# Attention of a hybrid decoder trunk in phases of two heads, one division at its end, and small extra products on TensorE

## The chip, the cores and the metric

The kernel runs on the eight cores of one Trainium2 chip (two dies of four cores), the same program on each. No core talks to another: each takes all the weights and computes 64 of the 512 output tokens. The metric is the time on the device, in microseconds (us), of the slowest core. The engines of a core have these names here: PE is TensorE's matmul, PEld its weight load, DVE is VectorE, ACT is ScalarE, POOL is GpSimd, SP is the engine that issues the transfers from memory. TensorE's clock has two levels, 1.2 and 2.4 GHz, and the profile prints what was granted as a share of the upper one (0.50 or 1.00).

## What is computed

Two layers over a sequence of 512 tokens of width 1024. What matters of the reference (layer 0, its attention part, and layer 1's convolution):

```python
def dilated_group_attention(q, k, v, rate, n_back):       # for (window, rate) = (128,1) (512,4) (2048,16)
    scores = jnp.einsum('brnqhd,brnkhd->brnhqk', qb, kk) * (dh ** -0.5)      # 8 heads of 64
    scores = jnp.where(mask[None, None, :, None], scores, NEG_INF)
    lse = jax.nn.logsumexp(scores, axis=-1)
    out = jnp.einsum('brnhqk,brnkhd->brnqhd', jnp.exp(scores - lse[..., None]), vv)
    ...
def mixer_ab(h, ...):                                     # A: gated MLP, B: attention, three groups
    wts = jax.nn.softmax(jnp.stack(lses), axis=0)
    b_out = jnp.sum(wts[..., None] * jnp.stack(outs), axis=0)
    return jnp.concatenate([a_out, b_out], axis=-1) @ w_out
def mixer_cd(h, ...):                                     # C: convolution of 31 taps, D: short one
    c = causal_depthwise_conv(c, conv_c_w) + conv_c_b
    c = jax.nn.silu(layer_norm(c, c_ln_g, c_ln_b))
    return jnp.concatenate([c, d], axis=-1) @ w_out
```

The three groups of a head are one softmax in the kernel: its scores are 512 columns, 256 near keys (window 128), then 128 keys for each of the two strided groups, which are computed in four residue classes of 32 query slots. Each layer ends with a SwiGLU block of width 2816.

## The kernel before

The weights, 115 MB in float32, stream through SBUF in chunks of 1 MB or 0.75 MB. The SP queue issues them in the order of use (`chunk`, L528 is its `load`), into a ring and some further slots; each issue waits until the chunk that lay in its slot is used up (`used`). So SP runs ahead of the products by some twenty chunks at most, and an issue behind a waiting one waits too.

TensorE has one program written out by hand:

1. `WARM_UP` = 21 products of zeros, 64x64x64 (L1028), while the first data are on their way.
2. The projections of layer 0: `project_first`, then `row_norms` (sums of squares, eight products with one column), then `project_half` for each tile (L872 to L874, three products each, on operands that ACT and DVE split into two parts). Near the end of the last projection block the scores of heads 0 and 1 are computed.
3. The attention loop over the heads `hd` = 0 to 7. `turn_probs(hd)` transposes the exponentials (four 128x128 transposes, L888). `scores(hd + 2)` multiplies queries by keys: one near product over 256 columns (L989), then eight class products of 32x128 (L993). An even head lies on partitions 0 to 63, an odd one on 64 to 127. `weigh(hd - 1)` multiplies the transposed exponentials by the values: two near products (L1002) and eight class products (L1007). All operands are float32, and each such product is two instructions in the trace, so L989 has x2 for one head. Into the loop are put the first own rows of the output projection (`row_own`, L1048).
4. Beside it DVE takes the masked scores and their maximum (L1498, L1499), ACT the exponential (L767), which gives the sum too, and the copy of the transposed tile out of PSUM (L762). There are two tiles of each kind (`sm`, `pT`, two PSUM banks for scores), so head `hd + 2` reuses what head `hd` had. `heads_out(e)` divides four heads at a time by their sums, after heads 3 and 7 (L1483, L1485); two transposes each (`TR_B`, `turn_b`) and two copies by ACT (`concat`, signalled as `cat_ready`) make the operand of the last four rows.
5. The rest of the output projection for the 64 own tokens (`row_own`, L1048) and the 32 halo tokens before them (`row_halo`, L1055); `last_halo_rows` has the transpose of the new residual (`turn_x`) in its middle, and its last product signals `rows_done`. Behind it come the products of the feed-forward block, then layer 1.
6. In layer 1 the convolution runs on DVE and POOL while TensorE ends the projections (`columns_of`, with `turn_y` before its last half); then TensorE waits for `conv_done`, takes the mean (`average`, L1292), waits for the squares (`csq_ready`), takes the variance (L1292 again) and goes on with the output projection `cd_out` (L1261), whose last four row blocks need `c_out` from ACT.

The feed-forward block of layer 1 follows, and two additions and two transfers of the result.

Of the kernel before, what the change touches and what calls it, by code (L numbers as in the profile page):

```python
# [25 lines left out]
ALU = mybir.AluOpType  # L26
# [4 lines left out]
P = 128  # L31
T = 512
OWN = 64
# [99 lines left out]
WARM_UP = 21  # L133
# [106 lines left out]
def build(nc, w_all, xT_d, xres_d, vecs_d, mats_d, qkg_d, rope_d, rows_d, sguw_d, wmask_d, amask_d, out):  # L240
    with ExitStack() as ctx:
# [431 lines left out]
        def _(act):  # L673
# [91 lines left out]
            for hd in range(HEADS):  # L765
# [3 lines left out]
                if hd >= 1:  # L769
                    prob_copy(hd - 1)  # L770
            prob_copy(HEADS - 1)
# [94 lines left out]
        def _(pe):  # L866
# [116 lines left out]
            def scores(hd):  # L983
# [5 lines left out]
                pe.matmul(ps[:, bank, 0:N0], qT[hr, 0, p, :], kT0[hr, p, :], start=True, stop=True)  # L989
                for g, kT in ((1, kT1), (2, kT2)):  # L990
# [6 lines left out]
            def weigh(hd):  # L997
# [3 lines left out]
                for a in range(2):  # L1001
                    pe.matmul(ps[:, PV[hd // 4], hc], pieces[:, a, :], v0[:, a, hc], start=(a == 0), stop=False,  # L1002
                              skip_group_check=True)
                for g, v in ((1, v1), (2, v2)):
                    for r in range(CLASSES):
                        sl = slice(SLOT * r, SLOT * r + SLOT)
                        ins = pe.matmul(ps[sl, PV[hd // 4], hc], pieces[:, 1 + g, sl], v[:, r, hc], start=False, stop=(g == 2),  # L1007
# [24 lines left out]
            for s, (t, half) in enumerate(STEPS):  # L1032
# [26 lines left out]
            def turn_b():  # L1059
                turn(TR_B + 1, b_nat[:, 2 * P:4 * P], P, (b_ready, 2))  # L1060
# [40 lines left out]
            for hd in range(HEADS):  # L1101
# [22 lines left out]
            turn_b()  # L1124
# [5 lines left out]
            last_halo_rows(C_OUT, range(2, KD), OUT[1], cat_a, TR_X1, 0)  # L1130
# [137 lines left out]
            def turn_y():  # L1268
                turn(TR_Y, h[:, 1, 0:3 * P], P, (y_ready, 1))
# [88 lines left out]
        def _(v):  # L1358
# [120 lines left out]
            def heads_out(e):  # L1479
# [297 lines left out]
```

## Time and profile before

| | |
|---|---|
| time, median of 3 runs | 408.02 us (407.81 to 408.03) |
| profiled execution: time | 408.59 us |
| its span on core 0, the slowest | 406.8 us |
| spans of the other cores | 402.8 to 404.8 us |
| PE busy | 392.3 us (96% of the span), 2874 instructions |
| DVE, ACT, POOL busy | 153.8, 116.1, 69.1 us |
| weights read | 115.25 MB from memory, 284 GB/s over the span |

The profile divides the span into stages by the lines of the code: the projections run from 10 to 172 us, the attention and its output projection from 173 to 205, the feed-forward block of layer 0 to 298, layer 1's mixer to 341, its feed-forward block to 402.5. A busy PE is not one at its peak, since matmuls overlap; it is the step from one row's start to the next row's that tells the rate. 1.79 us of the profiled execution's time (408.59 - 406.8) lie outside core 0's span.

### The profile page before, as it was taken

The numbers are of one execution on the slowest core, as the hardware profiler recorded it, in microseconds if no ns is written. First come the engines' busy times: TensorE is split into PE (matmuls) and PEld (weight loads), VectorE is DVE, ScalarE is ACT, GpSimd is POOL, SyncE is SP. The second block draws the span as 40 slices with busy tenths as digits, with TensorE's granted clock in tenths as the row PEclk, the third lists the DMA queues.
The fourth block names the chain that finished last, engine by engine and source line by source line (L and its number), as shares of the span: only waits on it lengthen the run. The fifth ranks groups of instructions, "written<-read, shape, count | busy, mean of one in ns | idle before, by whom it ended". The sixth has DMA issues, their size and how long they took to land.

```text
span 406.8 us, 6788 instructions; the slowest of 8 cores (402.8 to 406.8 us)
## 1 busy us (share of the span) xinstructions
PE 392.3 (96%) x2874; PEld 255.1 (63%) x2874; DVE 153.8 (38%) x337; ACT 116.1 (29%) x179; POOL 69.1 (17%) x89
## 2 busy tenths in 40 slices
PE   4999999999999999999999999999999879999995
PEld 4998689986799899846534334543367555333431
DVE  1777486777896881112121101000032762100000
ACT  3684742358622541164302010000012022010100
POOL 1003004462063663000000000000002950000000
PEclk9898999999999999999999999999999979999999
DMA  7999999739982255699598999999999999999991
GB/s 134 277 335 341 349 341 345 274 106 297 331 298 106 104 185 183 214 267 324 180 302 273 315 337 338 352 342 345 344 342 319 329 346 337 342 347 346 346 337 73
DMA packets 20094, 115.96 MB, mean 285 GB/s; under 512 B 2592, under 2 KB 3584, under 8 KB 8416
## 3 DMA queue, kind: packets, MB, share of 16 engines
q1 hardware_dynamic: 19776, 115.13, 85.3%
q8 instruction: 23, 0.38, 0.4%
q10 hardware_dynamic: 288, 0.39, 0.4%
q14 instruction: 7, 0.06, 0.0%
HBM read 115.25 MB, written 0.26 MB: 284 GB/s over the span
## 4 chain that ended last, share of the span: by engine, by line
PE 84%; DVE 6%; POOL 5%; DMA 2%; ACT 1%; issue 1%; SPq 0%; DVEq 0%; POOLq 0%; ACTq 0%
PE ps L1048 19%; PE ps L1261 16%; PE ps L872 10%; PE ps L874 9%; PE ps L873 9%; PE ps L1055 9%; PE ps L888 4%; POOL taps_pool L657 2%; DMA ring<-w_all 2%; POOL rot L630 1%; PE ps L989 1%; PE ps L993 1%; PE ps L1002 1%; DVE w_parts L1394 1%; DVE c_acc L1570 1%
## 5 line engine op out<-in xcount | busy, mean ns | idle before, releaser
L872 PE MATMUL ps<-w_parts,xg 128*128 128x512 f32 (+1 forms) x204 | 83.7, 410 | 0.0
L874 PE MATMUL ps<-w_parts,xg 128*128 128x512 f32 (+1 forms) x204 | 81.4, 399 | 0.0
L873 PE MATMUL ps<-w_parts,xg 128*128 128x512 f32 (+1 forms) x204 | 81.2, 398 | 0.0
L1394 DVE TENSOR_TENSOR w_parts<-ring,w_parts 128x1024 fp32r<-128x1024 f32 x40 | 50.7, 1287 | 17.2 <-ACT w_parts L677 16.4
L874 PEld LDWEIGHTS ps<-w_parts,xg 128*128 128x128 f32 (+1 forms) x204 | 52.2, 256 | 5.0
L873 PEld LDWEIGHTS ps<-w_parts,xg 128*128 128x128 f32 (+1 forms) x204 | 52.5, 257 | 4.6 <-issue 0.2
L872 PEld LDWEIGHTS ps<-w_parts,xg 128*128 128x128 f32 (+1 forms) x204 | 52.2, 256 | 4.8 <-issue 0.2
L677 ACT ACTIVATE w_parts<-ring 128x1024 fp32r<-128x1024 f32 x40 | 42.1, 1059 | 26.7 <-PE ps L874 26.5
L657 POOL TENSOR_TENSOR taps_pool<-cT,vecs 128x992 f32<-128x992 f32 x5 | 13.5, 2730 | 156.3 <-ACT cT L827 155.9
L1537 DVE SCALAR_TENSOR_TENSOR h<-ps,rstd,sil 128x256 f32<-128x256 f32 (+4 forms) x10 | 4.7, 513 | 56.4 <-PE ps L1048 49.8
L1048 PE MATMUL ps<-ring,x_turned 128*64 128x512 f32 (+2 forms) x120 | 22.9, 520 | 0.0
L1261 PE MATMUL ps<-ring,x3T 128*64 128x384 f32 (+1 forms) x96 | 18.8, 533 | 0.0
L628 POOL TENSOR_TENSOR kn<-kn,qkg 128x128 f32<-128x128 f32 (+1 forms) x13 | 8.9, 687 | 45.8 <-DVE kn L1411 45.3
L1048 PEld LDWEIGHTS ps<-ring,x_turned 128*64 128x64 f32 x120 | 8.0, 136 | 11.0 <-issue 9.9
L1048 PE MATMUL ps<-ring,hT 128*64 128x512 f32 x64 | 14.3, 595 | 0.0
L1633 DVE SCALAR_TENSOR_TENSOR h<-ps,rstd,sil 128x512 f32<-128x512 f32 (+1 forms) x3 | 2.1, 707 | 30.6 <-PE ps L1261 30.6
L726 ACT ACTIVATE sq<-ps 128x512 f32<-128x512 f32 (+1 forms) x13 | 7.7, 591 | 19.9 <-DVE kn L1411 10.5
L1048 PE MATMUL ps<-xg_raw,x_turned 128*64 128x256 f32 (+2 forms) x80 | 13.1, 460 | 0.0
L1498 DVE MEMSET gate_cell<- 128x1 f32 x8 | 0.5, 59 | 33.0 <-PE ps L993 33.0
L1511 DVE TENSOR_TENSOR x_own<-x_own,ps 128x512 f32<-128x512 f32 x2 | 1.4, 688 | 30.2 <-PE ps L1048 30.2
L1261 PEld LDWEIGHTS ps<-ring,x3T 128*64 128x64 f32 x96 | 6.6, 137 | 9.4 <-issue 9.2
L778 ACT ACTIVATE hT<-ps 128x512 f32<-128x512 f32 (+1 forms) x3 | 1.7, 562 | 37.5 <-PE ps L888 37.5
(230 smaller groups left out, 525.8 us busy)
## 6 DMA issues: line engine op xcount, KB each, us to landing
ring<-w_all SPq DMA_DIRECT2D x54, 1024.0 KB, 18.4
w_raw<-w_all SPq DMA_DIRECT2D x16, 1024.0 KB, 19.3
xg_raw<-w_all SPq DMA_DIRECT2D x12, 1024.0 KB, 19.3
ring<-w_all SPq DMA_DIRECT2D x10, 768.0 KB, 20.5
extra<-w_all SPq DMA_DIRECT2D x5, 1024.0 KB, 20.7
extra<-w_all SPq DMA_DIRECT2D x3, 768.0 KB, 6.5
xT<-xT_d SPq DMA_DIRECT2D x8, 256.0 KB, 9.1
ring<-w_all SPq DMA_DIRECT2D x8, 256.0 KB, 9.7
```

Of the source, the lines that this page charges most:

```text
L628: step(pool.tensor_tensor(x[:, :, 0:16], x[:, :, 0:16], gains, ALU.mult))
L657: pool.tensor_tensor(taps_pool[:, n % 2], *tap_products(i, OWN // 2 * e, OWN // 2), ALU.mult)\
L677: act.activation(part_of(0, u), raw_unit(u), ACT.Copy).then_inc(hi_ready, 1)
L726: act.activation(sq[0:n, i % 2, :], src, ACT.Square).then_inc(kq_squared, 1)
L872: pe.matmul(o, x_hi, hi, start=first, stop=False)
L873: pe.matmul(o, x_lo, hi, start=False, stop=False)
L874: return pe.matmul(o, x_hi, lo, start=False, stop=last)
L888: ins = pe.transpose(ps[:, tr_bank(n), i * rows_in:(i + 1) * rows_in], src[:, i * P:(i + 1) * P], ident[0:rows_in, 0:rows_in])
L1048: ins = pe.matmul(ps[OWN * e:OWN * e + OWN, bank, 0:n], x[:, HALO:Q], ws[e], start=first, stop=last, skip_group_check=True)
L1055: ins = pe.matmul(ps[SLOT * j:SLOT * j + SLOT, bank, at:at + n], x[:, 0:HALO], ws[j], start=first, stop=last, skip_group_check=True)
L1261: ins = pe.matmul(ps[OWN * e:OWN * e + OWN, bank, 0:n], x, ws[e], start=first, stop=last, skip_group_check=True)
L1394: v.tensor_tensor(part_of(1, u), raw_unit(u), part_of(0, u).bitcast(F32), ALU.subtract)\
```

## The change

- `WARM_UP` becomes 57.
- `busy(count)` is new: `count` products of the identity's first 64 columns by themselves, into a PSUM bank that nobody reads. There are 12 before `turn_y` (`BUSY_Y`), 15 before the wait for `conv_done` (`BUSY_C`), 6 before the wait for `csq_ready` (`BUSY_V`).
- The loop runs over pairs of heads: both turns, then `score_pair` (near scores of both, class scores of both), then near weighing of both and class weighing of both. Even heads' results lie in one PSUM bank, odd ones' in the other. ACT does two exponentials, then two copies.
- `heads_out` runs once, after all heads: one reciprocal, two multiplications. The rows 2 and 3 of the output projection, own and halo, leave the loop and the end, and stand around the transposes of the result; `last_halo_rows` has four rows instead of six.

```diff
-WARM_UP = 21
+WARM_UP = 57
+BUSY_Y, BUSY_C, BUSY_V = 12, 15, 6
@@ scalar
-                if hd >= 1:
+                if hd % 2 == 1:
                     prob_copy(hd - 1)
-            prob_copy(HEADS - 1)
+                    prob_copy(hd)
@@ tensor
+            def score_pair(hd):
+                near_scores(hd)
+                near_scores(hd + 1)
+                class_scores(hd)
+                class_scores(hd + 1)
...
-                    scores(0)
-                    scores(1)
+                    score_pair(0)
+
+            def busy(count):
+                for _ in range(count):
+                    pe.matmul(ps[0:OWN, STAT, OWN:2 * OWN], ident[:, 0:OWN], ident[:, 0:OWN], start=True, stop=True)
...
-            for hd in range(HEADS):
+            for hd in range(0, HEADS, 2):
...
-                elif hd < 3:
-                    pe.wait_ge(*raw_ready(C_OUT + 1))
-                    row_own(hd + 1, C_OUT, OUT[0], cat_a)
                 turn_probs(hd)
+                turn_probs(hd + 1)
                 if hd + 2 < HEADS:
-                    scores(hd + 2)
-                if hd == HEADS - 1:
-                    turn(TR_B, b_nat[:, 0:2 * P], P, (b_ready, 1))
-                if hd >= 1:
-                    weigh(hd - 1)
-            weigh(HEADS - 1)
+                    score_pair(hd + 2)
+                weigh_near(hd)
+                weigh_near(hd + 1)
+                weigh_classes(hd)
+                weigh_classes(hd + 1)
+
+            pe.wait_ge(*raw_ready(C_OUT + 1))
+            for r in (2, 3):
+                row_own(r, C_OUT, OUT[0], cat_a)
+            turn(TR_B, b_nat[:, 0:2 * P], P, (b_ready, 1))
+            turn_b()
+            for r in (2, 3):
+                ins = row_halo(r, C_OUT, OUT[1], cat_a)
+            ins.then_inc(chunk_done, 1)
...
-            last_halo_rows(C_OUT, range(2, KD), OUT[1], cat_a, TR_X1, 0)
+            last_halo_rows(C_OUT, range(4, KD), OUT[1], cat_a, TR_X1, 0)
...
             def turn_y():
+                busy(BUSY_Y)
                 turn(TR_Y, h[:, 1, 0:3 * P], P, (y_ready, 1))
...
+            busy(BUSY_C)
             pe.wait_ge(conv_done, 1)
             average(c_acc, 2).then_inc(mean_done, 1)
             turn(TR_GB, sil[:, 0, 0:2 * P], P, (gb_ready, 1))
 
+            busy(BUSY_V)
             pe.wait_ge(csq_ready, 1)
@@ vector
-            def heads_out(e):
+            def heads_out():
...
-                if hd == 6:
-                    heads_out(0)
-            heads_out(1)
+            heads_out()
```

TensorE in the middle of the attention loop, before (L888 turns a head, L989 and L993 are its scores, L1002 and L1007 its weighing; v0 holds the near values, v1 and v2 the classes'):

```order
L888 MATMUL ps<-ident,sm 128x128 x4
L989 MATMUL ps<-kT0,qT 128x256
L993 MATMUL ps<-kT12,qT 32x128 x8
L1002 MATMUL ps<-v0,pT 128x64 x2
L1007 MATMUL ps<-v1,pT 32x64 x4
L1007 MATMUL ps<-v2,pT 32x64 x4
```

and with the change (L889, L990, L999, L1015, L1024 are the same operations):

```order
L889 MATMUL ps<-ident,sm 128x128 x8
L990 MATMUL ps<-kT0,qT 128x256 x2
L999 MATMUL ps<-kT12,qT 32x128 x16
L1015 MATMUL ps<-v0,pT 128x64 x4
L1024 MATMUL ps<-v1,pT 32x64 x4
L1024 MATMUL ps<-v2,pT 32x64 x4
L1024 MATMUL ps<-v1,pT 32x64 x4
L1024 MATMUL ps<-v2,pT 32x64 x4
```

The five groups of one head have become five groups of two heads. TensorE at the end of the loop, before:

```order
L888 MATMUL ps<-ident,sm 128x128 x4
L888 MATMUL ps<-ident,kn 128x128 x2
L1002 MATMUL ps<-v,pT 128x64 x2
L1007 MATMUL ps<-v,pT 32x64 x8
L1002 MATMUL ps<-v,pT 128x64 x2
L1007 MATMUL ps<-v,pT 32x64 x8
L1048 MATMUL ps<-ring,kn 64x512 x2
L888 MATMUL ps<-ident,kn 128x128 x2
L1048 MATMUL ps<-ring,kn 64x512 x6
L1055 MATMUL ps<-ring,cat_a 32x256 x8
L1055 MATMUL ps<-ring,kn 32x256 x4
L888 MATMUL ps<-ident,x_own 128x128 x4
```

and with the change:

```order
L889 MATMUL ps<-ident,sm 128x128 x8
L1015 MATMUL ps<-v,pT 128x64 x4
L1024 MATMUL ps<-v,pT 32x64 x16
L1069 MATMUL ps<-ring,cat_a 64x512 x4
L889 MATMUL ps<-ident,kn 128x128 x4
L1076 MATMUL ps<-ring,cat_a 32x256 x8
L1069 MATMUL ps<-ring,kn 64x512 x8
L1076 MATMUL ps<-ring,kn 32x256 x12
L889 MATMUL ps<-ident,x_own 128x128 x4
L1076 MATMUL ps<-ring,kn 32x256 x4
```

The four transposes of the attention's result (`ident,kn`) stand together behind two own rows of A (`cat_a`), and the halo rows 2 and 3 behind them. TensorE around the convolution, with the change (L1318 is `average`, L1286 `cd_out`):

```order
L1069 MATMUL ps<-ring,x_turned 64x256 x8
L1064 MATMUL ps<-ident 64x64 x12
L889 MATMUL ps<-ident,h 128x128 x3
L1069 MATMUL ps<-ring,x_turned 64x256 x8
L1064 MATMUL ps<-ident 64x64 x15
L1318 MATMUL ps<-c_acc,mats 128x64 x4
L889 MATMUL ps<-ident,sil 128x128 x2
L1064 MATMUL ps<-ident 64x64 x6
L1318 MATMUL ps<-c_sq,mats 128x64 x4
L1286 MATMUL ps<-ring,ccat 64x256 x28
```

Only the three rows of L1064 are new there; the others stand in the same order before.

## Rows read from the trace of the kernel before

**Rows 1.** Busy time by stage; PEclk, the granted clock, is third from last
```profile
9.70:13.00 3.30, 3.00 (x7) 2.52 (x8) 2.26 (x4) 2.42 (x5) 0.00 (x0) 0.50 1.03 358
37.00:40.40 3.40, 3.40 (x10) 2.20 (x9) 2.99 (x13) 1.04 (x2) 0.00 (x0) 0.50 1.00 333
330.60:337.30 6.70, 6.30 (x30) 4.29 (x32) 3.14 (x13) 2.83 (x6) 0.29 (x1) 0.50 1.01 352
```

**Rows 2.** Timeline, PE at the start: start, length, line, tiles, shapes, count
```profile
0.99 4.74 PE L1028 MATMUL ps<-st_t 128*64 128x64 f32 x42 [0.99 <-DVE st_t L1417]
10.00 2.07 PE L931 MATMUL ps<-w_parts,xg 128*128 128x512 f32 x4 [4.27 <-ACT w_parts L707]
...
13.36 1.10 PE L937 MATMUL ps<-w_parts,xg 128*128 128x512 f32 x4
14.30 0.40 PE L872 MATMUL ps<-w_parts,xg 128*128 128x512 f32 x1
```

**Rows 3.** Timeline, PE, from the scores of heads 0 and 1 to what follows
```profile
167.26 0.70 PE L989 MATMUL ps<-kT,qT 64*128 64x256 f32 x2
...
169.65 0.63 PE L872 MATMUL ps<-w_parts,xg 128*128 128x512 f32 x1
```

**Rows 4.** Timeline, attention loop: its first turn, then one head's cycle
```profile
176.50 0.66 PE L888 MATMUL ps<-ident,sm 128*128 128x128 f32 x4
...
185.77 0.66 PE L888 MATMUL ps<-ident,sm 128*128 128x128 f32 x4
...
186.36 0.70 PE L989 MATMUL ps<-kT,qT 64*128 64x256 f32 x2
...
186.98 0.64 PE L993 MATMUL ps<-kT,qT 64*32 64x128 f32 x16
...
187.55 0.66 PE L1002 MATMUL ps<-v,pT 128*128 128x64 f32 x4
...
187.82 0.69 DVE L1499 CUSTOM_DVE_ANT_0 sm<-ps,kn 128x512 f32<-128x512 f32 x1
...
188.50 0.66 PE L888 MATMUL ps<-ident,sm 128*128 128x128 f32 x4
...
189.18 0.19 ACT L767 ACTIVATION_READ_ACCUMULATOR sm<-sm,nmax 128x1 f32 x1
```

**Rows 5.** Timeline, PE behind the loop: own rows, then halo rows
```profile
197.82 1.08 PE L1048 MATMUL ps<-ring,kn 128*64 128x512 f32 x4
198.83 0.44 PE L888 MATMUL ps<-ident,kn 128*128 128x128 f32 x2
199.20 2.79 PE L1048 MATMUL ps<-ring,kn 128*64 128x512 f32 x12
201.92 1.07 PE L1055 MATMUL ps<-ring,cat_a 128*32 128x256 f32 x16
```

**Rows 6.** Timeline, PE around the convolution
```profile
324.81 0.55 PE L888 MATMUL ps<-ident,h 128*128 128x128 f32 x3 [1.36 <-DVE h L1537]
...
328.86 1.10 PE L1292 MATMUL ps<-c_acc,mats 128*128 128x64 f32 x8 [1.64 <-DVE c_acc L1587]
...
331.00 1.97 PE L1292 MATMUL ps<-c_sq,mats 128*128 128x64 f32 x8 [0.81 <-ACT c_sq L842]
```

**Rows 7.** The same stretch in the timeline of all engines
```profile
332.90 8.45 PE L1261 MATMUL ps<-ring,ccat 128*64 128x256 f32 x56
...
341.27 0.44 PE L888 MATMUL ps<-ident,x_own 128*128 128x128 f32 x2
```

**Rows 8.** Last transfer into w_raw (issue, landing), its products, an earlier issue by SP
```profile
L528 SPq DMA_DIRECT2D w_raw<-w_all x1: 3138/3138/3138, 362.9 to 362.9; - x1
...
DMA to landing us min/median/max: 34.4/34.4/34.4
```

**Rows 9.** Timeline: the products on that buffer, and SP's issue at 214.73 us
```profile
397.16 3.60 PE L1261 MATMUL ps<-w_raw,h1T 128*64 128x512 f32 x16
...
214.73 13.66 SPq L528 DMA_DIRECT2D ring<-w_all  x8
```

More of the change, by code:

```diff
@@ L981, in row_norms, with near_scores @@
                 ins.then_inc(stat_ready, 1)
-            def scores(hd):
+            def near_scores(hd):
                 p, r0 = hd // 2, HEAD * (hd % 2)
@@ L989, in scores, with class_scores @@
                 pe.matmul(ps[:, bank, 0:N0], qT[hr, 0, p, :], kT0[hr, p, :], start=True, stop=True)
+            def class_scores(hd):
+                p, r0 = hd // 2, HEAD * (hd % 2)
+                hr = slice(r0, r0 + HEAD)
+                bank = SCORE[hd % 2]
                 for g, kT in ((1, kT1), (2, kT2)):
@@ L995, in scores, with weigh_near @@
                 ins.then_inc(scores_done, 1)
-            def weigh(hd):
+            def score_pair(hd):
[3 more added lines that the diff above has]
+                class_scores(hd + 1)
+            def weigh_near(hd):
                 hc = slice(HEAD * hd, HEAD * hd + HEAD)
@@ L1001, in weigh, with weigh_classes @@
                 for a in range(2):
-                    pe.matmul(ps[:, PV[hd // 4], hc], pieces[:, a, :], v0[:, a, hc], start=(a == 0), stop=False,
+                    pe.matmul(ps[:, PV[hd % 2], hc], pieces[:, a, :], v0[:, a, hc], start=(a == 0), stop=False,
                               skip_group_check=True)
+            def weigh_classes(hd):
+                hc = slice(HEAD * hd, HEAD * hd + HEAD)
+                pieces = pT[:, hd % 2, :].rearrange("p (c q) -> p c q", c=4)
                 for g, v in ((1, v1), (2, v2)):
@@ L1006, in weigh @@
                         sl = slice(SLOT * r, SLOT * r + SLOT)
-                        ins = pe.matmul(ps[sl, PV[hd // 4], hc], pieces[:, 1 + g, sl], v[:, r, hc], start=False, stop=(g == 2),
+                        ins = pe.matmul(ps[sl, PV[hd % 2], hc], pieces[:, 1 + g, sl], v[:, r, hc], start=False, stop=(g == 2),
                                         skip_group_check=True)
@@ L1059, in turn_b @@
             def turn_b():
-                turn(TR_B + 1, b_nat[:, 2 * P:4 * P], P, (b_ready, 2))
+                turn(TR_B + 1, b_nat[:, 2 * P:4 * P], P, None)
             def some_columns(c, at, n):
@@ L1123, in _ @@
             row_own(4, C_OUT, OUT[0], cat_a)
-            turn_b()
             row_own(5, C_OUT, OUT[0], cat_a)
@@ L1477, in _ @@
                     ins.then_inc(gated, 1)
-            def heads_out(e):
-                hs, hc = slice(4 * e, 4 * e + 4), slice(4 * e * HEAD, (4 * e + 4) * HEAD)
-                v.wait_ge(exp_done, 4 * e + 4)
-                link(v.reciprocal(rden[:, hs], den[:, hs]))
-                v.wait_ge(pv_done, 4 * e + 4)
-                v.tensor_tensor(b_nat[:, hc].rearrange("p (h d) -> p h d", h=4),
-                                ps[:, PV[e], hc].rearrange("p (h d) -> p h d", h=4),
-                                rden[:, hs].unsqueeze(2).to_broadcast([P, 4, HEAD]), ALU.mult).then_inc(b_ready, 1)
+            def heads_out():
+                v.wait_ge(exp_done, HEADS)
+                link(v.reciprocal(rden[:], den[:]))
+                v.wait_ge(pv_done, HEADS)
+                for odd in range(2):
+                    ins = v.tensor_tensor(b_nat.rearrange("p (h o d) -> p o h d", h=4, o=2)[:, odd],
+                                          ps[:, PV[odd], :].rearrange("p (h o d) -> p o h d", h=4, o=2)[:, odd],
+                                          rden[:].rearrange("p (h o) -> p o h", o=2)[:, odd].unsqueeze(2)
+                                          .to_broadcast([P, 4, HEAD]), ALU.mult)
+                ins.then_inc(b_ready, 1)
             v.wait_ge(ident_loaded, 16)
```

## The prediction

> **What bounds the kernel now.** I read the busy time by stage first, then TensorE's timeline at the places of the change, then the transfers at the end. In the timeline the reader is to look at the step from one row's start to the next: almost everywhere TensorE's next group begins when the last one's instructions are through, whatever the other engines do. So the end is set by TensorE's program, and three things in it are not useful work at full speed: the stages in which its granted clock is 0.50, the lower of its two levels [rows 1]; the openings of its many short groups in the attention loop [rows 4]; and the waits around the convolution [rows 6]. The last view concerns what comes next: the weights' last transfers land only just before their products [rows 8, 9].
>
> **Start (WARM_UP).** Today 21 products take 4.74 us, 0.226 us each, and then TensorE waits 4.27 us for the first operand, at 10.00 [rows 2]. The clock is 0.50 from 9.7 to 13.0 [rows 1]: the eight projection products from 10.00 to 13.36 take 3.36 us, 0.42 each, while the four from 13.36 to 14.30 take 0.94, 0.235 each [rows 2]. Products that fill the wait until 10.00 should keep the clock up; the gain is 8 x (0.42 - 0.235) = 1.5 us. The 36 added products lie in the wait of 4.27 us, and cover holds only if all 57 are done in 9.0 us (0.99 to 10.00), 0.158 us each on average. No row shows such a product at full clock; the bounds are 0.226 and half of it, 0.113 us, so 12.9 and 6.4 us in all. I take a mixture, about 24 at the slow rate before the clock rises and 33 at the fast one, 5.4 + 3.7 = 9.1 us, and so no delay. At the upper bound the projections start 3.9 us late.
>
> The Trainium skill (TensorE: Matmul & The Clock Gate, LDWEIGHTS) puts a weight load at its columns over 1.2 GHz: 53 ns for 64 columns, twice for a float32 product of two instructions, 0.107 us as an estimate. By that page the 33 fast products would take 3.5 us in place of 3.7; the sum stays.
>
> **Attention: groups.** The groups between the rows of [rows 4] take 0.59 us (turn), 0.62 (near scores), 0.57 (class scores) and 0.95 (both weighings); a head is 188.50 - 185.77 = 2.73 us. A group pays an opening: four instructions of an own row take 1.01 us, twelve take 2.72 [rows 5], so four more cost 0.855 and the opening is 0.155 us. With two heads in a group the second head pays none. Both turns: 0.59 + 0.435 = 1.02 us. Both weighings: 0.95 + 0.64 = 1.59. The scores are the disputed part. The second head's operands lie on the other 64 partitions, and its first instruction might run beside the first head's last one. If so, the pair of near scores costs 0.62 + 0.31 = 0.93 us and that of class scores 0.57 + 0.31 = 0.88; if nothing overlaps, 1.24 and 0.99. I take the overlap: the pair shares no partitions, and nothing else is changed between its products. The nearest row speaks neither way: today the near scores of head 1 follow the class scores of head 0, of another shape, with no step saved (two heads from 167.26 to 169.65, 2.39 us [rows 3], twice 0.62 + 0.57).
>
> The Trainium skill (same page, Part 3: Packing small matmuls) says that matmuls on different row groups of the array run together, a few ns apart. Taken in full, the second head's scores would be nearly free. It is a rival below (full overlap), with its price from rows.
>
> **Attention: the new wait.** Fewer openings are not all gained, for the exponentials come in pairs too. From the start of a head's class scores to the end of its exponential it is 189.37 - 186.98 = 2.39 us [rows 4]. The second head of a pair comes later by a step of DVE, at least 0.69 us [rows 4], 0.88 with the clearing and reading around it (my estimate): 3.27 us. TensorE needs from there to its second turn 0.88 + 1.59 + 0.43 = 2.90. So it waits 0.37 us ahead of every second turn, and behind this wait on its queue stand the pair's scores, for which DVE and ACT wait in turn. The period of a pair is 3.27 + 0.59 + 0.93 = 4.79 us against 5.46 today (5.10 without overlap). The whole loop: 1.95 to the first class scores, two periods, 3.27 to the last turn, and 2.57 (turn, two copies by ACT, four weighings) to the end: 17.4 us. Today it is 197.82 - 176.50 = 21.3 [rows 4, 5], of which two own rows (2.0) and two transposes (0.4) only move; 18.9 remain. The gain is 1.5 us (0.6 without overlap). Scores of heads 0 and 1: 2.39 - 1.81 = 0.55 (0.15). Behind the loop the same products stand in three groups fewer, 0.4 us. The division now waits for all heads, about 1.1 us of DVE, and is covered by the own rows 2 and 3 (1.87 us); its transposes and ACT's copies are covered by the halo rows 2 and 3. In return only one halo row, not three, lies between `turn_x` and the product that needs its result, which by my count is just enough. Sum for attention: **2.4 us** (1.15 without overlap). With the start, TensorE comes to the feed-forward block **3.9 us** earlier.
>
> **Convolution (BUSY).** The waits are 1.36, 1.64 and 0.81 us [rows 6]; 12, 15 and 6 products at 0.113 take 1.36, 1.70 and 0.68. So they fill them and cost 0 to 0.1 us; at 0.226 they would cost 3.65. If the clock stays up, the second average takes 1.10 us in place of 1.97 [rows 6], and of the `cd_out` products from 332.90 on [rows 7] those until 337.3 lose half their time today [rows 1]: 2.2 us. Together 3.0 to 3.1; the wait for ACT's `c_out`, which moves with the average, takes 0.1. **3.0 us** for TensorE, 6.9 in all.
>
> **What is late next.** Today the last but one chunk lands at 362.9 + 34.4 = 397.3 [rows 8], and its products are the second half of those from 397.16, so they begin at 398.9 [rows 9]: 1.6 us to spare. With 34 us from issue to landing the transfers run without pause; their stream starts anew where SP had to wait for the first used chunks of the feed-forward block, at 214.73 [rows 9]. That point moves with TensorE, by 3.9 us; the gain of the convolution comes behind it and moves no transfer. So the end moves by 3.9 + 1.6 = 5.5 us, not by 6.9, and TensorE waits for the last chunks. In the profiled execution 408.59 becomes 403.1 us (span 401.3); the median 408.02 becomes **402.5 us**.
>
> **Rivals.**
> - *No overlap in the scores.* TensorE runs them one after the other, as the step in [rows 3] leaves possible. Attention gives 1.15, the end 1.5 + 1.15 + 1.6 = 4.25: 403.8 us. Chance 0.18.
> - *The transfers are not the bound.* If their stream gains from slots that come free earlier (chunk C_OUT + 1 is now released before the loop's output rows, not behind them), all 6.9 us arrive: 401.1 us. Against it: the wait of SP at 214.73 lies behind them. Chance 0.12.
> - *The other slow stretch goes as well.* From 37.0 to 40.4 the clock is 0.50 too, behind `row_norms` [rows 1]; the change doesn't touch it, but TensorE comes there earlier. Without it 1.7 us more: 400.8 us. Chance 0.12.
> - *Full overlap.* Each period loses another 0.31 us, 0.9 in all: 401.6 us. Chance 0.05.
> - *The clock falls at the convolution all the same.* Only the 3.9 us stay: 404.1 us. Chance 0.06.
> - *The extra products are slow, and so a delay.* Place: ahead of the first projection and of the three waits. Price: 3.9 + 3.65 us at 0.226 us each, with no gain of clock. Against it stands 2.4 of attention: 413.2 us, slower. It decides from 0.158 us per product at the start, and turns the sign where the delays exceed 2.4 us. For it: today's 21 products run at the slow rate to their end. Against it: in the projections the clock rose behind eight products. Chance 0.04.
> - *Gains and delays cancel*, within 0.2%. Chance 0.03.
>
> **How the numbers follow.** The forecast has a chance of 0.40, at 402.5 us. The rivals above 403 us and below 402 us lie between 400.8 and 404.1; with the unknown sizes of the wait (0.37 us a pair) and of the products, 400.2 to 404.8 holds 8 in 10. A measurement of this kernel can tell about 0.2% (0.8 us) from no change. Faster by more: 0.93; within: 0.03; slower: 0.04.
>
> **What would show it.** In the changed profile: the first projection product at 10.0 us with steps of 0.235 from there; near scores with x4 in a group of 0.93 us; a wait of TensorE of 0.3 to 0.4 us for `sm` from ACT at every second turn; the first product on `x_turned` 3.9 us earlier; no clock of 0.50 between 320 and 340; and at the very end waits of TensorE for the last transfers. It is wrong if TensorE's last groups still follow each other without a gap, if the extra products push the first projection or the averages, or if the scores of a pair take 2.2 us.

## The result, and the profile after

| | kernel before | changed kernel |
| --- | --- | --- |
| time, slowest core | 408.02 us (median of 4, 407.81 to 408.96) | 402.98 us (median of 4, 401.17 to 404.11) |
| ratio | | 0.9865, 95% interval 0.9838 to 0.9893 |
| profiled execution: time, span | 408.59, 406.8 us | 404.11, 402.2 us |

The forecast was 402.5 us in a range of 400.2 to 404.8. The time fits, but not by the sum that led to it: the term for attention was far too small, and the slowest core gave nearly all of it back in a stop that the kernel before doesn't have. In some executions of either kernel the cores of one die show a lower granted clock and take 10 to 60 us longer; no time below is of such an execution, and of their traces only cores and stretches that kept their clock are read.

The spans of all cores (span, mean granted clock of TensorE) say where to look:

```profile
core 0: 397.8 us, clock 1.000
core 1: 397.6 us, clock 0.994
core 2: 396.4 us, clock 1.000
core 3: 398.5 us, clock 0.994
core 4: 397.0 us, clock 0.996
core 5: 402.2 us, clock 0.987
core 6: 397.5 us, clock 0.995
core 7: 399.1 us, clock 1.000
```

Seven cores are 7.7 to 10.4 us below the slowest one of before (406.8); one, core 5, is 3 to 6 us behind the others. The metric is that one. In the other three executions of the changed kernel it is core 1 (401.9, clock 0.987), core 7 (399.4) and core 6 (400.4).

**Attention on a core whose clock holds.** Timeline of TensorE (PE) on core 0, two pairs of heads; columns: start, length, line, tiles, shapes, count, and in brackets the idle time ahead and what ended it. L889 is the turn, L990 and L999 the near and the class scores, L1015 and L1024 the weighing:

```profile
177.11 1.42 PE L889 MATMUL ps<-ident,sm 128*128 128x128 f32 x8
178.45 0.70 PE L990 MATMUL ps<-kT,qT 64*128 64x256 f32 x4
179.09 0.69 PE L999 MATMUL ps<-kT,qT 64*32 64x128 f32 x32
179.71 1.10 PE L1015 MATMUL ps<-v,pT 128*128 128x64 f32 x8
180.75 0.65 PE L1024 MATMUL ps<-v,pT 128*32 128x64 f32 x32
181.52 1.41 PE L889 MATMUL ps<-ident,sm 128*128 128x128 f32 x8
182.87 0.70 PE L990 MATMUL ps<-kT,qT 64*128 64x256 f32 x4
183.50 0.69 PE L999 MATMUL ps<-kT,qT 64*32 64x128 f32 x31
184.92 0.27 PE L999 MATMUL ps<-kT,qT 64*32 64x128 f32 x1 [0.74 <-issue]
```

Read it from start to start. A pair takes 181.52 - 177.11 = 4.41 us, against twice 2.73 before [rows 4]. The near scores of two heads take 179.09 - 178.45 = 0.64 us and the class scores 0.62, where one head took 0.62 and 0.57: the second head costs next to nothing. The trace's single records show why. The four near instructions of this pair start at 178.454, 178.461, 178.774 and 178.781 us, so the second head's run beside the first head's, 7 ns behind them; one head's two start at 186.357 and 186.677 before. That the pair shares one opening does not explain it: turns and near weighings, which use all 128 partitions, share theirs too, and the second head costs 0.44 and 0.45 us there (1.03 against 0.59, 1.04 against 0.59). The wait that I put ahead of the second turn is there too, not in the PE rows but in those of TensorE's weight loads (same core, engine PEld):

```profile
177.10 0.42 PEld L889 LDWEIGHTS ps<-ident,sm 128*128 128x128 f32 x4 [0.28 <-ACT sm L768]
177.86 0.42 PEld L889 LDWEIGHTS ps<-ident,sm 128*128 128x128 f32 x4 [0.34 <-ACT sm L768]
```

A turn that has nothing to wait for takes 1.03 us (173.01 to 174.04 on this core), so the loop's turns hold 0.31 us of wait, and 0.19 lie ahead of them.

**A stop that was not there before.** The last row of the timeline above: one class-score instruction of 32 comes 0.74 us late, and what it waits for is "issue", which means no semaphore and no other engine that the profile shows. On core 5 the same instruction is later still, and more follows (PE, core 5):

```profile
185.37 0.69 PE L999 MATMUL ps<-kT,qT 64*32 64x128 f32 x31
187.32 0.27 PE L999 MATMUL ps<-kT,qT 64*32 64x128 f32 x1 [1.26 <-issue]
...
190.69 1.97 PE L1015 MATMUL ps<-v,pT 128*128 128x64 f32 x8
192.59 1.08 PE L1024 MATMUL ps<-v,pT 128*32 128x64 f32 x32
```

and the busy time by stretch of the same core (stretch, length, PE busy, PEclk, DMA share, GB/s), for the start, for the second slow stretch of [rows 1], for the second averages of the convolution and what follows, and for the loop's end:

```profile
9.70:13.00 3.30, 3.30 (x14) 1.00 1.14 361
37.00:40.40 3.40, 3.40 (x11) 0.67 1.01 398
330.60:337.30 6.70, 6.58 (x60) 1.00 1.03 337
189.40:196.30 6.90, 6.90 (x56) 0.51 0.77 245
```

Behind the stop the clock is 0.50, its lower level (1.2 GHz), for 6.9 us: the near weighing takes 1.90 us instead of 1.04. So from the first near scores to the row totals of layer 0 (L990 to L1162) this core takes 44.54 us, before it was 44.79 on every core, and the other cores now take 40.70 (core 4 and 6) to 41.41 (core 7). PE on core 0 before, its end of the stretch that starts at 167.26 [rows 3], and both ends on core 6 with the change:

```profile
212.05 0.38 PE L1137 MATMUL ps<-ssum,mats 128*128 128x1 f32 x2
...
165.51 0.70 PE L990 MATMUL ps<-kT,qT 64*128 64x256 f32 x4
206.21 0.38 PE L1162 MATMUL ps<-ssum,mats 128*128 128x1 f32 x2
```

Elsewhere both slow stretches that the extra products aim at are gone: 1.00 where [rows 1] had 0.50. The third, around 37 us, which the change doesn't touch, was there on four cores before (0, 1, 5 and 7) and is there on five now (1, 3, 4, 5 and 6).

**Convolution and end.** PE on core 0, to be laid beside [rows 6, 7], and in the last row the last chunks on core 7:

```profile
321.18 1.91 PE L1064 MATMUL ps<-ident 128*64 128x64 f32 x30
323.02 1.10 PE L1318 MATMUL ps<-c_acc,mats 128*128 128x64 f32 x8
323.96 0.39 PE L889 MATMUL ps<-ident,sil 128*128 128x128 f32 x2
324.28 0.91 PE L1064 MATMUL ps<-ident 128*64 128x64 f32 x12
325.16 1.10 PE L1318 MATMUL ps<-c_sq,mats 128*128 128x64 f32 x8
326.19 6.60 PE L1286 MATMUL ps<-ring,ccat 128*64 128x256 f32 x56
332.73 0.44 PE L889 MATMUL ps<-ident,x_own 128*128 128x128 f32 x2
...
392.29 1.94 PE L1286 MATMUL ps<-w_raw,h1T 128*64 128x512 f32 x8 [1.33 <-DMA w_raw<-w_all]
```

The 56 products take 6.54 us to the next row instead of 8.37; the waits are filled. The last row has the wait for the last transfers: four cores have it (core 0 0.54 us, core 1 0.32, core 6 0.19, core 7 1.33), core 5 does not.

The sum for the slowest cores of the two profiled executions, first product to end of the last:

| stage | before, core 0 | after, core 5 | difference |
| --- | --- | --- | --- |
| start of the first projection product | 10.00 | 9.64 | -0.4 |
| to the row sums | 23.91 | 23.56 | -0.3 |
| to the first near scores | 133.35 | 133.58 | +0.2 |
| to the row totals of layer 0 | 44.79 | 44.54 | -0.3 |
| to the averages of the convolution | 116.81 | 116.87 | +0.1 |
| averages | 4.04 | 3.17 | -0.9 |
| last block | 69.58 | 67.74 | -1.8 |
| output, end of span | 4.3 | 3.1 | -1.2 |

The last line is chance, not the change: on the other cores of the kernel before the tail takes 3.1 to 3.4 us as well. The first three lines give 0.5 us together, where the forecast had 1.5. A first weights piece came late on core 5 (DVE waited 2.25 us for it, and TensorE then 0.42 us for DVE ahead of the row sums), and its clock is 0.50 around 37 us.

### The profile page after: what moved, and what is told of

The parts are those of the page before. It is cut to its first block, busy times and chain, and to the rows that moved or that the text cites. A ratio compares the mean times of both kernels' runs of the same rounds, so it can differ in the third digit from the quotient of the medians.

```text
span 402.2 us, 7061 instructions; the slowest of 8 cores (396.4 to 402.2 us)
## 1 busy us (share of the span) xinstructions
PE 394.7 (98%) x3012; PEld 260.5 (65%) x3012; DVE 154.1 (38%) x336; ACT 116.3 (29%) x179; POOL 68.0 (17%) x89
## 4 chain that ended last, share of the span: by engine, by line
PE 81%; DVE 6%; SPq 3%; POOL 3%; DMA 3%; issue 2%; ACT 2%; DVEq 0%; POOLq 0%; ACTq 0%
PE ps L1069 21%; PE ps L1286 16%; PE ps L1076 10%; PE ps L873 8%; PE ps L875 8%; PE ps L874 8%; PE ps L889 4%; SPq L529 3%; DMA ring<-w_all 3%; POOL rot L631 1%; DVE kn L1464 1%; PE ps L1064 1%; DVE w_parts L1422 1%; DVE st_m L1431 1%; PE ps L1015 1%
## 5 line engine op out<-in xcount | busy, mean ns | idle before, releaser
L1286 PE MATMUL ps<-ring,x3T 128*64 128x384 f32 (+1 forms) x96 | 18.8, 533 | 0.0
L1286 PEld LDWEIGHTS ps<-ring,x3T 128*64 128x64 f32 x96 | 6.6, 137 | 9.4 <-issue 9.2
```

Of the source, the lines that this page charges most:

```text
L1286: ins = pe.matmul(ps[OWN * e:OWN * e + OWN, bank, 0:n], x, ws[e], start=first, stop=last, skip_group_check=True)
```

## Experiments

What the runs must decide: whether the transfers or the clock set the end; why the second head is free; and what the late product is, by a theory that TensorE's code arrives too late against the rival that it is something of this product (its bank, its operands). Beside the time of the slowest core I give the **typical core**: the median span over all cores of all executions that count. It is 404.7 us for the kernel before (208 spans) and 398.6 for the changed one (56).

### The attention part alone, and the products alone

```diff
-WARM_UP = 57
-BUSY_Y, BUSY_C, BUSY_V = 12, 15, 6
+WARM_UP = 21
+BUSY_Y, BUSY_C, BUSY_V = 0, 0, 0
```

> The attention part alone: 21 warm-up products, none in the gaps of the convolution. My prediction had 2.4 us for attention, with a wait for the exponentials at every second turn, and no wait for the last transfers (they allow 2.4 + 1.6): 408.0 - 2.4 = 405.6 us. The rival, full overlap of the scores of a pair, as the trace of the changed kernel shows it (near and class scores of two heads in 0.64 + 0.62 us): 3.6 to 4.1 us on each core whose clock holds, so 404.2 us, and less on a core whose TensorE is stopped in the loop. On that stop (the last class-score product of heads 6 and 7 was late by 0.2 to 1.3 us on seven cores, with no semaphore to wait for, beside a transfer of code): there are 36 products fewer ahead of the loop. If the stop belongs to a place in the code, it is gone from this product and is found 36 products later in the program, or is hidden; if it belongs to the product, it stays.

Measured: 403.59, 403.97 and 405.55 us, ratio 0.9902 (0.9867 to 0.9937); typical core 400.25, 4.5 below before. From the first near scores to the row totals six cores take 40.70 to 40.83 us, cores 6 and 7 take 41.55. Attention therefore gives 4.1 us, not 2.4. The late instruction is still there, on two cores, and it is another one (PE, core 6):

```profile
190.90 0.42 PE L1024 MATMUL ps<-v,pT 128*32 128x64 f32 x14
191.90 0.31 PE L1024 MATMUL ps<-v,pT 128*32 128x64 f32 x7 [0.57 <-issue]
```

With 36 warm-up products fewer, 72 instructions, a class weighing stands where the class score stood. I number a matmul instruction by how many stand before it in the trace: the late one is 1,096 here and 1,097 in the changed kernel (a record or two may be missing). On cores 4, 5 and 6 of this run number 970 is late too, by 0.16 to 0.35 us.

The other half, the kernel before with `busy` and its three calls, and

```diff
-WARM_UP = 21
+WARM_UP = 57
+BUSY_Y, BUSY_C, BUSY_V = 12, 15, 6
```

> The small products alone: the kernel before with 57 warm-up products and 12, 15 and 6 in the gaps of the convolution. My prediction: TensorE gains 1.5 us at the start and 3.0 us at the convolution, but the last transfers allow only 1.5 + 1.6 = 3.1 us: 404.9 us, with waits of TensorE for the last chunks. The rival (the transfers are not the bound for the slowest core): 1.3 at the start and 2.6 at the convolution, as the changed kernel's trace has them, all arrive: 404.1 us.

Measured: one execution, 406.86 us; typical core 402.75. The clock is up (core 1, 1.00 from 320 to 340 us), the averages and the last block take 3.17 + 67.74 us on the cores that don't wait, as in the changed kernel. So TensorE gains what the trace of the changed kernel has, yet only 2 us arrive at the typical core. Part is the transfers: core 2 and 3 wait 0.61 us for the last of them, core 4 and 5 0.34 and 0.22. Part is the start, which I had read on core 0 alone. The first projection product of the kernel before starts between 6.68 us (core 7) and 10.00 us (core 0), as its operand comes; with 57 products ahead of it none starts before 9.17. On core 0 these products cost 0.2 us (10.19), on a core whose operand comes as early as core 7's they cost 2.5 us. The forecast's 1.5 us hold at most for a core whose operand is as late as core 0's. One time is too few for a verdict on 404.9 against 404.1; both are below it.

### The scores of a pair, head by head

```diff
                 near_scores(hd)
-                near_scores(hd + 1)
                 class_scores(hd)
+                near_scores(hd + 1)
                 class_scores(hd + 1)
```

> The changed kernel with one thing undone: the scores of a pair are written head by head (near, class, near, class), as before, and not near, near, class, class. If the second head's products are nearly free because they alternate with the first head's partitions product by product in a group of one shape: two heads take 2.39 us again instead of 1.26, less the wait of 0.3 us that this hides, so a pair's period is 5.2 to 5.5 us instead of 4.41, and the four pairs cost 3.3 to 4.4 us: 406.3 to 407.4 us. If any neighbours on the other 64 partitions overlap, whatever their shape: no change, 403.0 us.

Measured: one execution, 405.37 us; typical core 401.0, 2.4 above the changed kernel. PE of core 1, one pair:

```profile
180.53 0.70 PE L990 MATMUL ps<-kT,qT 64*128 64x256 f32 x2
181.16 0.64 PE L999 MATMUL ps<-kT,qT 64*32 64x128 f32 x16
181.73 0.70 PE L990 MATMUL ps<-kT,qT 64*128 64x256 f32 x2
182.36 0.64 PE L999 MATMUL ps<-kT,qT 64*32 64x128 f32 x16
182.93 1.10 PE L1015 MATMUL ps<-v,pT 128*128 128x64 f32 x8
```

The scores are back at 2.40 us, 1.14 more than the 1.26 above; the turn's wait is gone, so the pair takes 5.04 us, and the stretch to the row totals 43.77 us on every core, 3.07 more than 40.70. The order decides. A near group behind a class group saves nothing, though its operands lie on the other 64 partitions; the gain comes when the two heads' products of one shape stand side by side. Four pairs at 1.14 us, less three waits of 0.50 that go with them, are the 3.07 measured; I had counted 0.3 us for the wait, and so 3.3 to 4.4. No core shows the late instruction here: the loop needs 0.63 us more for each pair, and comes to number 1,097 at 187 to 191 us instead of 184 to 187.

### Ten warm-up products fewer

```diff
-WARM_UP = 57
+WARM_UP = 47
```

> The changed kernel with 47 warm-up products instead of 57: the rest of TensorE's program comes 10 products earlier in the code, nothing else moves. Theory (code loading): the stop of up to 1.26 us belongs to the place in the code where a transfer of 16 KB of instructions has to have landed. The last class-score product of heads 6 and 7 is then not late on any core; the place comes 10 products further on, among the turns and weighings, where it costs less or is hidden; and no core falls to a clock of 0.50 in the stretch from 189 to 196 us. The slowest core gains up to 3.4 us until the transfers bound it: about 400.5 to 401.5 us. Rival (the stop belongs to the product, its bank or its operands): the same product is late by as much, 403.0 us. Of the start: 47 products at the trace's rates end 1.0 us sooner, so that TensorE waits a little ahead of the first projection on every core; if that lets the clock fall again it costs up to 1.5 us.

Measured: 400.13, 401.66 and 402.43 us, ratio 0.983 (0.9792 to 0.9867). The late class score of heads 6 and 7 is on time on all eight cores, and seven of them take 40.70 us from the near scores to the row totals. Core 1 shows the stop once more, at number 1,097 again, which is now in the class weighing:

```profile
184.93 0.41 PE L1024 MATMUL ps<-v,pT 128*32 128x64 f32 x11
185.76 0.53 PE L1024 MATMUL ps<-v,pT 128*32 128x64 f32 x21 [0.42 <-issue]
```

It costs 0.25 us there, since the next turn's wait takes in the rest. So the stop belongs to a place in the code and not to a product: with 57, 47 and 21 warm-up products it is at the same count, in three different places of the computation. What arrives at that count is seen in the DMA records of queue q8, of the kind "instruction", one packet of 16,384 bytes at a time. I take it for TensorE's code: there are 23 packets in the whole trace, and the engine with by far the most instructions is TensorE (3,012 matmuls and as many weight loads):

```
changed kernel    core 0  core 1  core 2  core 3  core 4  core 5  core 6  core 7
transfer starts   182.55  182.53  181.83  183.30  182.40  184.68  182.10  182.30
it takes            0.96    0.91    0.96    0.91    0.98    1.07    0.96    1.39
number 1,097      184.92  184.88  184.25  185.62  184.83  187.32  184.51  185.02
difference          2.37    2.35    2.42    2.32    2.43    2.64    2.41    2.72
stop (issue)        0.74    0.45    0.46    0.45    0.17    1.26    none    0.91
```

In this trace the instruction never runs sooner than 2.32 us behind the start of that transfer, and in no trace sooner than 2.19; where the loop comes to it earlier, it waits, and core 6 comes just in time. The transfer's end is the closer tie. On the 30 cores of all traces that stop at this count the instruction comes 1.0 to 1.6 us behind the end, but 2.2 to 4.6 us behind the start: on core 7 of the attention run the transfer takes 3.41 us, and the instruction comes 4.58 us behind its start and 1.17 behind its end. In the run with the scores by head, where a pair takes 5.04 us, the same instruction comes 2.49 us or more behind the start and no stop shows. The Trainium skill (Runtime: NRT & Kernel Launch, Instruction fetch mechanics) says that an engine's code is fetched in blocks of 16 KiB, 256 instructions, while the one before runs, and that this is mostly hidden. The size agrees with the packets, and the two late counts of the attention run, 970 and 1,096, lie 126 products with their weight loads apart, which is about one block; hidden it is not, with up to 1.3 us on seven of eight cores. The changed loop runs its 32-column products, 64 instructions per 1.2 us of scores and weighing, sooner than before, and there the cover ends. Why the transfer starts only then is open.

### The second average without its products

```diff
-BUSY_Y, BUSY_C, BUSY_V = 12, 15, 6
+BUSY_Y, BUSY_C, BUSY_V = 0, 0, 0
```

> The changed kernel with 57 warm-up products and without the 12, 15 and 6 in the gaps of the convolution. My prediction: TensorE comes to the feed-forward block as early as with them, and loses 3.0 us from the convolution on; the transfers still come 3.9 us earlier than before and would allow 1.6 more, so 408.0 - 3.9 = 404.1 us, 1.6 more than my forecast. By the trace of the changed kernel: the averages and the last block take 2.6 us more (73.6 us instead of 71.0), of which a core gives back what it waits for the last transfers (0 to 1.3 us): 404.3 to 405.6 us. If the products have nothing to do with the clock: 403.0 us, and no 0.50 from 320 to 340.

Measured: 404.65 us (median of 10, 402.74 to 408.78), ratio 0.9911 (0.9876 to 0.9945); typical core 399.8. The second average is slow again, and the clock 0.76 to 0.78 (PE, core 3, timeline and then stretches):

```profile
322.25 1.10 PE L1318 MATMUL ps<-c_acc,mats 128*128 128x64 f32 x8 [1.64 <-DVE c_acc L1615]
324.38 1.97 PE L1318 MATMUL ps<-c_sq,mats 128*128 128x64 f32 x8 [0.81 <-ACT c_sq L843]
...
320.00:327.00 7.00, 4.55 (x28) 0.78 1.01 355
327.00:335.00 8.00, 8.00 (x56) 0.76 0.97 336
```

From the averages to the end of the last block this core takes 73.6 us, the changed kernel on a core without a wait 70.9 (core 2, 322.34 to 393.25): the 33 products give 2.7 us to TensorE. At the typical core 1.2 us of them arrive (399.8 to 398.6), at the slowest 1.0 (404.65 to 403.7, the median of all seven executions of the changed kernel), where the intervals of the two overlap. Here just one core waits for the last chunks, and 0.43 us. That is the shape of the forecast, but the traces show only part of the 1.5 us that are missing as transfers: in the changed kernel's two traces (14 cores, without cores 0 and 1 of the second) the last block takes 0.7 us more than 67.74 on average. The rest is open.

### The row sums spread out

Where the changed kernel's clock is 0.50 around 37 us, that follows 2.6 us of row sums, 16 instructions of one column. Here they stand two and two between the products of the second projection's first half:

```diff
-            row_norms()
             for s, (t, half) in enumerate(STEPS):
-                project_half(t, half)
+                project_half(t, half, s == 0)
...
+                    if norms:
+                        norm_two(k)
```

> The changed kernel with its eight row sums not in a row of 16 instructions ahead of the second projection, but two behind each product triple of its first half. One cause of the clock of 0.50 from 35 to 40 us on five of eight cores is suspected: TensorE does 2.6 us of very narrow products there. If so, no core shows 0.50 between 30 and 45 us, those cores gain 1.7 us, and so do the runs in which one of them is the slowest: 401.3 to 402.5 us, less than the full 1.7, since the last transfers then bind on more cores (waits of 0.5 to 2 us for w_raw at the end). Rival (the clock there does not depend on the row sums): still 0.50 somewhere from 30 to 45 us, 403.0 us. The late instruction in the attention loop is at the same count in the program (1097), and stays.

Measured: 402.20, 402.85, 406.03, 408.48 and 409.49 us, ratio of the first three 0.9853 (0.9813 to 0.9893); their typical core 399.55, no gain. In the two longest, which the ratio leaves out, a single core is the slow one (406.6 and 407.7 us); the trace of one of them has it as core 6. The other seven show no 0.50 from 30 to 45 us. But the time from the first projection to the near scores is then 154.9 us, where the changed kernel has 154.5 on cores that stay up and 156.0 on those that fall: 1.1 us, not 1.7. And a core can lose much more: core 6 waited 2.55 us for DVE at the second projection. The next run has the same.

```diff
-WARM_UP = 57
+WARM_UP = 47
```

together with the row sums spread as above.

> Both edits together, 47 warm-up products and row sums spread: TensorE loses neither the stop in the loop (at most 0.4 us on a core) nor the clock at 35 to 40 us. If the edits add up: 399.5 to 400.8 us, bound by the last transfers on most cores, with waits for w_raw of 1 to 2 us. If the transfers give all of it back: 402.0 us, as with 47 warm-up products alone.

Measured: 400.64, 405.51, 405.63 and 405.88 us, ratio 0.9899 (0.9838 to 0.9961). The 400.64 is as expected, the others are not, and they are slower than the 400.13 to 402.43 with 47 products alone. PE of core 0, the slowest but one, with the stretch behind it:

```profile
35.77 0.47 PE L873 MATMUL ps<-w_parts,xg 128*96 128x512 f32 x1 [3.34 <-DVE w_parts L1427]
...
36.00:46.00 10.00, 10.00 (x34) 0.53 1.01 349
```

and what DVE did there:

```profile
27.83 0.69 DVE L1461 TENSOR_TENSOR w_parts<-ring,w_parts 128x512 fp32r<-128x512 f32 x1 [2.90 <-ACT w_parts L708]
28.43 0.42 DVE L1466 COPY kn<-sq 128x512 f32<-128x512 f32 x1
28.96 5.47 DVE L1469 TENSOR_TENSOR kn<-kn,sq 128x512 f32<-128x512 f32 x7
34.49 3.50 DVE L1427 TENSOR_TENSOR w_parts<-ring,w_parts 128x1024 fp32r<-128x1024 f32 x3
```

The last piece of the first weights reached this core late; behind it DVE has 5.9 us of squares to add before it splits the weights of the second projection. The row of sums, useless as it looked, covered 2.6 us of that split. Without it TensorE waits 3.34 us, the clock falls, and the core comes to the near scores at 171.56 us, where the ones without the late piece come at 163.9 to 164.6. The row sums don't remove this loss, they shorten it. Core 7 of the run with 47 products alone has the same late piece, with DVE's rows at the same times (27.83, 28.43, 34.49), and the row sums where they were (PE):

```profile
34.59 3.49 PE L980 MATMUL ps<-vecs,kn 128*128 128x1 f32 x16 [2.04 <-DVE kn L1464]
```

Its clock falls too (0.50 from 34.6 to 41.4 us), but it comes to the near scores at 168.92 us, 2.64 earlier. The idea of a gain of 1.7 us falls: the row sums are a cover on late cores, worth 2.6 us between these two.

### Fewer bytes at the end

Added to the kernel of both edits, at the load of the chunks; it leaves three quarters of two chunks out, so its output is not that of the reference:

```diff
+                if c in (C_D0 + 2, C_D0 + 4):
+                    load(raw(c)[:, 0:W], src[:, 0:W], loaded[raw_slot(c)])
+                    return
```

> The kernel of both edits with less to transfer: of two of the feed-forward block's last chunks (the third and fifth of the down projection) only a quarter is loaded, 1.5 MB less, some 4.5 us of the stream at 340 GB/s; their products take what stands in the buffer. This part of the weights is left out of the result, the work of the engines is the same. If the end is bound by the last transfers, as my prediction had it: the waits for w_raw at the end go, and it is 1 to 2 us faster than the kernel of both edits. If TensorE's own program is the bound on the slowest core: within 0.5 us of it.

Measured: 399.25, 399.63, 406.61 and 407.16 us; in the last, the one with a trace, core 0 waits 3.93 us for DVE at 36 us as above, and in the other core 0 is the slow one too. The first two stand against 400.64, the one execution of the kernel of both edits without such a core; typical core 396.65 against 397.65. All waits for the last chunks are gone. So the transfers are the bound of a core on which nothing else went wrong, and worth 1.0 to 1.4 us, by two executions against one; they are not the bound of a core whose clock fell.

### The changed kernel again, and against 47 warm-up products

> The changed kernel unedited, as the partner of the next one in the same rounds: 403.0 us by the first comparison, 5 us below the kernel before. By the theory of code loading and clock its slowest core is in most executions one whose TensorE was late at instruction 1097 and then ran at 0.50 for some us (mean granted clock 0.987), or one whose last first-weights piece landed after 25 us.

> The changed kernel with 47 warm-up products, again, now against the changed kernel itself. If the late instruction at 1097 sets the slowest core of the changed kernel: 0.7 to 1.5 us faster than that kernel, 401.5 to 402.3 us. If the difference of the first comparison (402.05 against 402.98 us on another day) was chance: within 0.4 us of each other. Traces: row of groups from the first near scores to the first row totals 40.7 us on nearly all cores.

Measured: changed 402.64, 404.52, 405.03 us, ratio 0.9898 (0.9856 to 0.9939); with 47 products 400.73 and 402.83, ratio 0.9847 (0.9808 to 0.9886). These intervals overlap. The medians are 2.7 us apart, where 0.7 to 1.5 were expected. With the first comparisons it is 403.7 (seven executions) against 401.66 (five), and the typical core, which rests on 56 and 40 spans, 398.6 against 396.8. So 47 is the better number, by about 2 us; on the slowest core alone the runs don't prove it. Not all of it is the stop. With 57 products TensorE starts the projection when they are through, on core 2 at 10.08 us though ACT had its operand ready at 6.53; over the 16 cores of two traces each the first projection product stands at 9.8 us on average with 57 and at 9.2 with 47.

In the changed kernel the stop is there again, and again a core falls behind it (PE of core 3, then its stretch):

```profile
184.94 0.27 PE L999 MATMUL ps<-kT,qT 64*32 64x128 f32 x1 [1.26 <-issue]
...
186.00:193.00 7.00, 7.00 (x87) 0.55 0.63 203
```

It takes 44.47 us to the row totals. A stop alone doesn't decide it: in the run without the products of the convolution core 0 stood still for 1.30 us and kept 1.00 (41.79 us), and with 47 products core 6 for 1.17 us (41.71 us).

## Why the prediction came out right, and where it was wrong

- **Start: this term did not arrive on the slowest core.** The 57 products take 8.2 to 9.5 us, about the 9.1 forecast, and the eight slow ones take 2.12 us to the next row (10.08 to 12.20 on core 2) instead of 3.36 [rows 2]: 1.24 us, not 1.5, since the first four pay an opening. What the step missed is that 10.00 us is core 0's operand alone; on other cores of the kernel before TensorE starts up to 3.3 us earlier, and there the products are in the way. On core 5, the slowest of the changed kernel, the late weights piece and the clock of 0.50 around 37 us took the rest: it comes to the near scores at 166.78 us, 0.5 earlier than core 0 before (167.26), where the sum had 1.5.
- **Attention, the scores: this step failed.** I took the second head at half its price (0.93 and 0.88 us a pair). It takes 0.64 and 0.62. This is the rival of full overlap, to which I gave 0.05. The Trainium skill (TensorE: Matmul & The Clock Gate, Part 3: Packing small matmuls) has it so: products on different row groups run together. The trace agrees, with starts 7 ns apart, and the run with the scores by head shows what it depends on here: side by side in one shape.
- **Attention, the rest.** Turns 1.03 us (forecast 1.02) and both weighings 1.62 (1.59) came as worked out; the wait is 0.50 us a pair, not 0.37, since TensorE is now earlier and the exponentials are not. A pair takes 4.41 us, the forecast was 4.79. The sum is 4.1 us on a core without a stop and 3.4 to 3.8 with one of 0.45 to 0.91 us, for which I had 2.4.
- **The slowest core** is the part that no rival of mine held: the stop at instruction 1,097, and on one core in eight the clock of 0.50 behind it. It took 3.8 of the 4.1 us from core 5. That the time came out as forecast is luck: attention gained 1.7 us more than I summed, the slowest core lost more than that again and 1.0 us of the start too, it had no wait for the transfers, where I had taken off 1.4, and 1.2 us of the 4.6 between the two spans are the chance of the tail. With the stop moved out of the way, and a shorter warm-up, the time is 401.66 us.
- **Convolution.** 2.7 us instead of 3.0; the averages 0.87, the last block 1.84. The stretch at 0.50 is gone on all cores, and comes back without the products.
- **The last transfers.** They bind, as forecast, on cores without another fault, by 1.0 to 1.4 us. Of the convolution's 3.0 us the forecast let 1.6 arrive; of the 2.7 measured 1.2 arrive at the typical core, and the waits seen explain part of what is missing. For the slowest core of the profiled execution the step failed: it has no such wait.
- **The other slow stretch.** I had read it on core 0 alone and had it as all or nothing. Before, four of eight cores have it, after the change five, and they are not the same ones.

## What to carry to other kernels

Where TensorE runs many short products, make the two that use different partitions neighbours in one shape: the second is then almost free, and a group of another shape between them takes all of it away. A phase that gets much denser in instructions can run out of code: look for a product that is late with no semaphore, at a fixed count of the program, and shift the count by a few products. And on eight cores read each cover on the latest and on the earliest core: a filler that is free where an operand comes late is a delay where it comes early, and a slow group that looks useless may hide another engine's work on the late ones.

## What the runs showed that I had not expected

- Code arrives late: 0.2 to 1.3 us at one instruction on seven of eight cores, tied to one 16,384-byte packet that starts 2.32 to 2.72 us before it and, over all traces, ends 1.0 to 1.6 us before it where TensorE stops.
- After such a stop the clock can be 0.50 for some 7 us, which costs some 2.7 us beyond the stop (44.5 us to the row totals against 41.8 with a stop of 1.30 us and no fall); it fell after stops of 1.03 and 1.26 us, and stayed up after stops of 1.01, 1.17 and 1.30. After waits of 2.5 to 3.9 us for DVE around 36 us it is 0.50 for some 10 us. What else decides is open.
- The slow stretch at 37 us goes with when the projection began: in the two profiled executions of the changed kernel the eight cores that began at 9.17 to 9.72 us have it, the eight that began at 9.95 to 10.45 don't. A start half a microsecond later is then 1.0 us faster at the near scores (core 1 began at 10.22 and was there at 164.70; core 0 began at 9.61 and was there at 165.66, second execution). In other runs this order does not hold (with 47 products cores that began at 8.43 and 8.89 us are without it and one at 9.17 has it; in the run with the products alone a core that began at 10.01 has it), so its cause stays open.
